# Modulation rows issued by ScalarE into a ring of four, instead of by SP into a ring of two

## The chip, the cores and the metric

One Trainium2 chip. The program runs on all 8 cores, each doing the same work on its own order of the tokens, with no communication between them. The metric is device time in microseconds of the slowest core.

## The reference

One layer of a hybrid decoder trunk on x (1 x 512 x 1024) with a condition c (1 x 1024), float32:

```
c_act = silu(c)
mod = c_act @ ada_w + ada_b                  # 1024 -> 9*1024
sh1, sc1, gt1, sh2, sc2, gt2, sh3, sc3, gt3 = split(mod)
h = rms(x) * (1 + sc1) + sh1
x = x + 0.5 * gt1 * ((silu(h @ w_gate) * (h @ w_up)) @ w_down)     # D_FF = 2816
h = rms(x) * (1 + sc2) + sh2
x = x + gt2 * mixer(h)         # two kinds of attention, gates, out projection
h = rms(x) * (1 + sc3) + sh3
x = x + 0.5 * gt3 * swiglu_2(h)
y = rms_final(x)
```

## The kernel before, in words

Every core computes the first feed-forward network (FFN1), the keys and the values for all 512 tokens, and everything behind that for its own 64 tokens. The weights come as one stream of slots of 128 x 2048 float32 (1 MB), numbered by n. In FFN1, slot 2i holds the gate columns and slot 2i+1 the up columns of turn i (`GU_IT` = 11 turns, so n = 0 to 21); n = 22 to 33 are the twelve slots of the down product, s = n - 22, of which every third (s = 2, 5, 8, 11) is of 1536 columns only.

Precision is kept by splitting: ScalarE writes a rounded copy of a slot (`hi(n)`, line 477, tile `whi_lo`), VectorE the rest (`lo(n)`, line 671, tile `raw_lo`, in place of `raw`), and TensorE makes three matmuls per product of blocks (`mm3`, lines 1070 to 1072). A slot of gate or up so is 8 x 2 x 3 = 48 matmuls of 512 columns ("product n"), a slot of 1536 columns 36. The first four slots (`LEAD`) come by another way, in the prologue. From n = 4 on a slot lands in one of three raw buffers and is split into one of three `whi` buffers; both are free when `slot_used` says that product n-3 is done.

Product n ends with an increment of `slot_used`. After a gate product ScalarE applies Silu to its two banks (line 525); after the up product VectorE multiplies (line 776), ScalarE writes the rounded copy of `hid` (line 530) and VectorE its rest (line 779).

Beside this the kernel computes `mod` on VectorE: a row block s of the transposed `ada_w`, 128 x 1024 (0.5 MB, here a "modulation row"), is multiplied with silu(c) and summed (`ada_block(s)`, line 713). The first 16 row blocks belong to the prologue; the other 56 (`N_ADA`) go through `ada_ring`, five for each turn: two between `lo(2i+3)` and the product of the turn, three behind `lo(2i+4)`; the last six lie between the down slots. They end before the second norm needs them.

The order on each engine is written out by hand, and each engine takes its instructions in that order. All transfers are issued by SP (`load(n)`, line 359, for weights, and `rows(s)`, line 387, for modulation rows, which waits for `ada_used`, the count of sums done). In a turn SP's program reads: five rows, `load(2i+5)`, `load(2i+6)`. ScalarE's reads: two Silus, `hi(2i+3)`, two copies of hid, `hi(2i+4)`. VectorE's reads: `lo(2i+3)`, two sums, two products, two rests of hid, `lo(2i+4)`, three sums.

Of the kernel before, what the change touches and what calls it, by code (L numbers as in the profile page):

```python
# [26 lines left out]
P = 128  # L27
D = 1024
T = 512
KC = D // P  # L30
# [16 lines left out]
SLOT = 2048  # L47
VF = GW + FH
WIDE = KC * VF
GU_IT = DFF // 256  # L50
DOWN_PARTS = ((0, 8), (8, 8), (16, 6))
N_FFN1 = 2 * GU_IT + 4 * len(DOWN_PARTS)
# [14 lines left out]
LEAD = 4  # L67
HALF = T // 2

TAIL_BANKS = ((2, 3), (4, 5))  # L70
N_ADA = 9 * KC - 2 * KC


def slot_sizes():
# [24 lines left out]
def build(nc, xt_in, cols_in, c_in, fb_in, ones_in, const_in, sel_in, ada_t, w_in, out):  # L99
    with ExitStack() as ctx:  # L100
        def sb(name, shape, dt=F32, where=ctx):
            return where.enter_context(nc.sbuf_tensor(name, shape, dt))

        def twice(name, shape, dt=F32, where=ctx):

            first = ExitStack()
            a_ = sb(name, shape, dt, where=first)
            first.close()
            return a_, sb(name + "_lo", shape, F32R, where=where)

        def sem(name):
            return ctx.enter_context(nc.semaphore(name))
# [18 lines left out]
        ffn1 = ExitStack()  # L131
# [5 lines left out]
        lead_hi = sb("lead_hi", [P, KC, LEAD * 256], F32R, where=pro)  # L137
        pro.close()
        hid1 = sb("hid1", [P, 2, FB, T], F32R, where=ffn1)
        ada_ring = sb("ada_ring", [P, 2, D], where=ffn1)  # L140
        c_row = sb("c_row", [P, D], where=ffn1)
        ffn1.close()


        post = ExitStack()
        raw_x = [twice(f"rawx{s}", [P, WIDE], where=post) for s in range(3)]
        mixed = ExitStack()
        h2 = sb("h2", [P, 2, KC, T], F32R, where=mixed)
        mixed.close()
# [5 lines left out]
        fv = sb("fv", [P, TB, FOXW], where=fox_v)  # L155
        fox_v.close()
        raw_v = twice("rawv", [P, SLOT], where=post)
        raw_y = [twice(f"rawy{s}", [P, WIDE], where=post) for s in range(2)]

        attention = ExitStack()  # L160
        before = ExitStack()
# [50 lines left out]
        x_landed = [sem(f"x_landed{k}") for k in range(KC)]  # L212
        data_landed, const_landed = sem("data_landed"), sem("const_landed")
        pro_landed = [sem(f"pro_landed{j}") for j in range(len(ada_pro))]
        ada_landed = [sem(f"ada_landed{s}") for s in range(2)]
        cact_ready, q_zero = sem("cact_ready"), sem("q_zero")
        sq_ready, sq_used, ss_done, var_ready, ln_ready, std_ready = (
            sem("sq_ready"), sem("sq_used"), sem("ss_done"), sem("var_ready"), sem("ln_ready"), sem("std_ready"))
        pro_summed, ada_used, mod_ready = sem("pro_summed"), sem("ada_used"), sem("mod_ready")
# [54 lines left out]
        def raw_of(n):  # L274
            return raw_all[raw_index[n]][0][:, 0:SIZES[n]]
# [16 lines left out]
        def landed(n):  # L292

            return landed_at[n]
# [7 lines left out]
        def slot(m):  # L302
            return N_FFN1 + m
# [16 lines left out]
        def gate_bank(i):  # L320

            return 4 * (i % 2)
# [7 lines left out]
        def half(e):  # L330
            return slice(e * HALF, (e + 1) * HALF)
# [22 lines left out]
        @block.sync  # L354
        def _(sp):
            def load(n):
                if raw_free[n]:
                    sp.wait_ge(*raw_free[n])
                sp.dma_start(raw_of(n), w_in[OFFSETS[n]:OFFSETS[n + 1]].rearrange("(p c) -> p c", p=P)).then_inc(landed(n)[0], 16)

            sp.dma_start(cols[:, :], cols_in).then_inc(data_landed, 16)
            sp.dma_start(ones_ident[:, :], ones_in).then_inc(data_landed, 16)
            def ada_rows(k):
                if k >= len(ada_pro):
                    sp.wait_ge(pro_summed, k + 1 - len(ada_pro))
                j = k % len(ada_pro)
                sp.dma_start(ada_pro[j][:, :, :], ada_t.rearrange("(j k p) r -> p j k r", j=9, p=P)[:, 0:2, k, :]).then_inc(pro_landed[j], 16)

            def lead_part(k):
                at = k * P * LEAD * 256  # L370
                sp.dma_start(lead_raw[:, k, :], w_in[at:at + P * LEAD * 256].rearrange("(p c) -> p c", p=P)).then_inc(lead_landed[k], 16)

            sp.dma_start(c_row[:, :], c_in).then_inc(c_landed, 16)
            for k in range(KC):
                sp.dma_start(xT[:, k, :], xt_in[:, k, :]).then_inc(x_landed[k], 16)
            for j in (1, 0):
                sp.dma_start(ada_pro[0][:, j, :], ada_t[j * D:j * D + P, :]).then_inc(first_rows[j], 16)
            for k in range(KC):
                lead_part(k)
                if k + 1 < KC:  # L380
                    ada_rows(k + 1)
            def rows(s):
                if s >= 2:
                    sp.wait_ge(ada_used, s - 1)
                else:
                    sp.wait_ge(pro_summed, KC)
                sp.dma_start(ada_ring[:, s % 2, :], ada_t[(2 * KC + s) * P:(2 * KC + s + 1) * P, :]).then_inc(ada_landed[s % 2], 16)

            for n in range(LEAD, LEAD + 3):
                load(n)  # L390
            rows(0)
            rows(1)
            for i in range(1, GU_IT):
                for j in range(5):
                    rows(5 * i - 3 + j)
                load(2 * i + 5)
                load(2 * i + 6)
            for n in range(2 * GU_IT + 5, N_FFN1):
                if n - 2 * GU_IT - 5 + 5 * GU_IT - 3 < N_ADA:
                    rows(n - 2 * GU_IT - 5 + 5 * GU_IT - 3)  # L400
                load(n)
            for m in LOADS[:7]:
                load(slot(m))

            sp.wait_ge(slot_used, N_FFN1)
            sp.dma_start(const[:, :], const_in).then_inc(const_landed, 16)
            sp.dma_start(sel[:, :], sel_in).then_inc(const_landed, 16)
            sp.dma_start(fbias[:, :], fb_in).then_inc(const_landed, 16)
            for m in LOADS[7:]:
                load(slot(m))  # L410
            for h in range(2):
                sp.wait_ge(y_out, h + 1)
                sp.dma_start(out[:, half(h)], tmpA[:, 1, half(h)]).then_inc(out_done, 16)
            sp.wait_ge(out_done, 32)
# [55 lines left out]
        def _(act):  # L470
            def hi(n):

                act.wait_ge(*landed(n))
                free = hi_free(n)
                if free:
                    act.wait_ge(*free)
                act.activation(hi_of(n), raw_of(n), ACT.Copy).then_inc(split_hi, 1)  # L477
# [13 lines left out]
            def std_of(r, dst, var):  # L491
                act.wait_ge(var_ready, r + 1)
                act.activation(dst, var, ACT.Sqrt).then_inc(std_ready, 1)

            act.wait_ge(c_landed, 16)
            act.activation(c_row[:, :], c_row[:, :], ACT.Silu).then_inc(cact_ready, 1)
            act.wait_ge(data_landed, 32)
# [6 lines left out]
            def lead_part(k):  # L504

                act.wait_ge(lead_landed[k], 16)
                act.activation(lead_hi[:, k, :], lead_raw[:, k, :], ACT.Copy).then_inc(lead_rounded, 1)
# [4 lines left out]
            for k in range(KC):  # L512
                act.wait_ge(pro_ready, k + 1)
                norm_hi(0, k)
                if k == 0:
                    act.activation(tmpB[:, 0, :], banks[6][:, :], ACT.Copy).then_inc(rstd_copied, 1)
                if k + 1 < KC:
                    lead_part(k + 1)
            hi(LEAD)
            for i in range(GU_IT):  # L520
                for f in range(2):
                    act.wait_ge(slot_used, 2 * i + 1)
                    if i:
                        act.wait_ge(up_free, 2 * i - 1 + f)
                    act.activation(tmpA[:, f, :], banks[gate_bank(i) + f][:, :], ACT.Silu).then_inc(gate_free, 1)
                if i:
                    hi(2 * i + 3)
                for f in range(2):
                    act.wait_ge(up_free, 2 * i + f + 1)
                    act.activation(hid1[:, 0, 2 * i + f, :], tmpB[:, f, :], ACT.Copy).then_inc(hid_hi_ready, 1)  # L530
                if i:
                    hi(2 * i + 4)

            def squares(b):
                act.wait_ge(x_updated, b + 1)
# [13 lines left out]
            for s in range(12):  # L549
                n = 2 * GU_IT + s  # L550
                if s % 3 == 2 and s < 11:
                    squares(2 * (s // 3))
                    squares(2 * (s // 3) + 1)
                if n + 3 < N_FFN1:
                    hi(n + 3)
            hi(slot(M_FK))
            hi(slot(M_FK + 1))
            tail_squares(0)
# [100 lines left out]
        def _(dve):  # L659
# [51 lines left out]
            def ada_sum(w_, at):  # L711

                return dve.scalar_tensor_tensor(out=w_, in0=w_, scalar=1.0, in1=c_row[:, :], op0=ALU.mult, op1=ALU.mult,  # L713
                                                accum_out=mod[:, at:at + 1])

            def ada_block(s):
                dve.wait_ge(ada_landed[s % 2], 16 * (s // 2 + 1))
                ada_sum(ada_ring[:, s % 2, :], 2 * KC + s).then_inc(ada_used, 1)

            def pro_sum(k, j):  # L720

# [67 lines left out]
            for s in range(12):  # L789
                n = 2 * GU_IT + s  # L790
# [19 lines left out]
                if s == 9:  # L810
                    dve.wait_ge(ada_used, N_ADA)
                    rest = mod[:, 3 * KC:9 * KC]
# [240 lines left out]
            for i, (width, _) in enumerate(CHUNKS):  # L1053
# [4 lines left out]
                n = width // 256 - 2  # L1058
# [487 lines left out]
```

## Time and profile before

| | us |
|---|---|
| median of the 3 runs shown | 674.94 |
| the runs | 657.24 to 704.6 |
| the profiled execution | 656.71 |
| its span on the slowest core (6) | 654.9 |
| spans of the eight cores | 638.2 to 654.9 |

The profiled execution is one run of its own; its span is from the first to the last instruction of the slowest core, and 1.8 us of its time lie outside. Rows below are of core 6 unless they say otherwise.

### The profile page before, as it was taken

What the parts mean: (1) busy time and instruction counts of PE and PEld (TensorE: products, weight loads), DVE (VectorE), ACT (ScalarE), POOL (GpSimd) and SP (SyncE); (2) the same over time, 40 slices, a digit from 0 to 9 for tenths busy, and PEclk for the clock granted to TensorE, in tenths of its full rate; (3) what the DMA queues carried; (4) which work ended last, traced back from release to release, by engine and by line L of the source; (5) the groups of instructions that cost most, each with busy time, mean ns of one, the idle gap of its engine ahead of it and who ended that gap; (6) DMA issues with size and microseconds to landing.
All of it is one profiled execution on the core that took longest, in us unless ns stands there. A gap on an engine that the chain in (4) does not pass through costs nothing.

```text
span 654.9 us, 7293 instructions; the slowest of 8 cores (638.2 to 654.9 us)
## 1 busy us (share of the span) xinstructions
PE 590.2 (90%) x3066; PEld 454.0 (69%) x3066; DVE 305.8 (47%) x469; ACT 163.4 (25%) x194; POOL 45.0 (7%) x59
## 2 busy tenths in 40 slices
PE   0699999798977988889879999999999999879995
PEld 0488888677866867778658888996786788433363
DVE  2898536274372552743653423565225646240003
ACT  5334413122131231221321321333124232020001
POOL 0131000000000000000000000000991000000000
PEclk9999999979989899899889999999999999979998
DMA  8999154635535456355372323747999464999991
GB/s 225 332 325 310 44 166 150 224 129 207 191 127 213 140 214 224 129 216 216 98 304 80 145 81 124 312 155 240 329 337 340 174 256 138 323 329 341 352 403 58
DMA packets 27488, 142.49 MB, mean 218 GB/s; under 512 B 3216, under 2 KB 3600, under 8 KB 17216
## 3 DMA queue, kind: packets, MB, share of 16 engines
q1 hardware_dynamic: 27456, 142.03, 61.8%
q8 instruction: 24, 0.39, 0.3%
q14 instruction: 8, 0.07, 0.0%
HBM read 141.75 MB, written 0.26 MB: 217 GB/s over the span
## 4 chain that ended last, share of the span: by engine, by line
PE 52%; DMA 18%; DVE 15%; ACT 8%; issue 5%; SPq 1%; DVEq 0%; ACTq 0%
PE bank L1070 11%; PE bank L1071 11%; PE bank L1072 11%; PE bank L1174 10%; DMA raw<-in_w_stream 10%; DVE ada_ring L713 7%; DMA ada_ring<-in_ada_t 7%; ACT whi_lo L477 6%; PE bank L1184 4%; DVE raw_lo L671 4%; DMA xT<-in_xt 1%; DVE tmpB L776 1%; ACT hid L530 1%; PE bank L1260 1%; PE bank L1193 1%
## 5 line engine op out<-in xcount | busy, mean ns | idle before, releaser
L1070 PE MATMUL bank<-h,whi_lo 128*128 128x512 f32 (+1 forms) x336 | 132.3, 394 | 20.9 <-DVE raw_lo L671 20.8
L671 DVE TENSOR_TENSOR raw_lo<-raw,whi_lo 128x2048 fp32r<-128x2048 f32 (+1 forms) x33 | 73.4, 2227 | 145.6 <-ACT whi_lo L477 145.6
L1071 PE MATMUL bank<-h,whi_lo 128*128 128x512 f32 (+1 forms) x336 | 131.0, 390 | 0.0
L1072 PE MATMUL bank<-h,raw_lo 128*128 128x512 f32 x288 | 115.6, 401 | 0.0
L477 ACT ACTIVATE whi_lo<-raw 128x2048 fp32r<-128x2048 f32 (+1 forms) x33 | 61.3, 1857 | 202.0 <-DMA raw<-in_w_stream 196.8
L1070 PEld LDWEIGHTS bank<-h,whi_lo 128*128 128x128 f32 x336 | 65.1, 194 | 38.3 <-DVE raw_lo L671 23.8
L1070 PE MATMUL bank<-hid,whi_lo 128*128 128x512 f32 (+1 forms) x220 | 79.1, 359 | 7.2 <-DVE raw_lo L671 7.2
L713 DVE SCALAR_TENSOR_TENSOR ada_ring<-ada_ring,c_row 128x1024 f32<-128x1024 f32 x56 | 66.8, 1220 | 32.2 <-DMA ada_ring<-in_ada_t 32.2
L1071 PE MATMUL bank<-hid,whi_lo 128*128 128x512 f32 (+1 forms) x220 | 78.5, 357 | 0.0
L1072 PE MATMUL bank<-hid,raw_lo 128*128 128x512 f32 (+1 forms) x220 | 78.4, 357 | 0.0
L1071 PEld LDWEIGHTS bank<-h,whi_lo 128*128 128x128 f32 x336 | 65.0, 194 | 12.6
L1072 PEld LDWEIGHTS bank<-h,raw_lo 128*128 128x128 f32 x288 | 55.8, 194 | 12.6
L1070 PEld LDWEIGHTS bank<-hid,whi_lo 128*128 128x128 f32 x220 | 42.6, 193 | 14.2 <-DVE raw_lo L671 8.0
L1071 PEld LDWEIGHTS bank<-hid,whi_lo 128*128 128x128 f32 x220 | 42.5, 193 | 6.0
L1072 PEld LDWEIGHTS bank<-hid,raw_lo 128*128 128x128 f32 x220 | 42.4, 193 | 6.1
L1070 PE MATMUL bank<-whi_lo,h 128*128 128x256 f32 (+2 forms) x112 | 34.3, 306 | 0.0
L1072 PE MATMUL bank<-whi_lo,h 128*128 128x256 f32 (+2 forms) x112 | 33.3, 298 | 0.0
L1070 PE MATMUL bank<-h,lead_hi 128*128 128x512 f32 x64 | 26.2, 410 | 2.8 <-DVE h L708 2.8
L434 POOL MEMSET q_dil<- 128x768 f32 x1 | 1.0, 953 | 398.0 <-DVE h L708 398.0
L530 ACT ACTIVATE hid<-tmpB 128x512 fp32r<-128x512 f32 x22 | 13.5, 632 | 53.5 <-DVE tmpB L776 53.5
L1071 PE MATMUL bank<-h,lead_hi 128*128 128x512 f32 x64 | 26.1, 408 | 0.0
L1072 PE MATMUL bank<-h,lead_lo 128*128 128x512 f32 x64 | 25.9, 405 | 0.0
(261 smaller groups left out, 726.0 us busy)
## 6 DMA issues: line engine op xcount, KB each, us to landing
raw<-in_w_stream SPq DMA_DIRECT2D x41, 1024.0 KB, 7.8
ada_ring<-in_ada_t SPq DMA_DIRECT2D x56, 512.0 KB, 4.4
rawz<-in_w_stream SPq DMA_DIRECT2D x8, 1024.0 KB, 6.4
ada_pro<-in_ada_t SPq DMA_DIRECT2D x7, 1024.0 KB, 10.2
rawx<-in_w_stream SPq DMA_DIRECT2D x6, 1024.0 KB, 8.7
rawy<-in_w_stream SPq DMA_DIRECT2D x6, 1024.0 KB, 9.6
rawh<-in_w_stream SPq DMA_DIRECT2D x6, 1024.0 KB, 22.4
lead<-in_w_stream SPq DMA_DIRECT2D x8, 512.0 KB, 11.9
```

The costliest lines, as they stand in the source:

```text
L477: act.activation(hi_of(n), raw_of(n), ACT.Copy).then_inc(split_hi, 1)
L530: act.activation(hid1[:, 0, 2 * i + f, :], tmpB[:, f, :], ACT.Copy).then_inc(hid_hi_ready, 1)
L671: dve.tensor_tensor(lo_of(n), raw_of(n), hi_of(n).bitcast(F32), ALU.subtract).then_inc(split_done, 1)
L713: return dve.scalar_tensor_tensor(out=w_, in0=w_, scalar=1.0, in1=c_row[:, :], op0=ALU.mult, op1=ALU.mult, accum_out=mod[:, at:at + 1])
L776: dve.tensor_tensor(tmpB[:, f, :], banks[gate_bank(i) + 2 + f][:, :], tmpA[:, f, :], ALU.mult).then_inc(up_free, 1)
L1070: pe.matmul(out_, a[0], b[0], start=first, stop=False)
L1071: pe.matmul(out_, a[0], b[1], start=False, stop=False)
L1072: return pe.matmul(out_, a[1], b[0], start=False, stop=last)
L1174: last = pe.matmul(banks[bank][s * OWN:(s + 1) * OWN, 0:w_], src[:, k, :], raw_of(n)[:, c0:c0 + w_], start=k == k_first, stop=k == k_last)
L1184: last = pe.matmul(banks[(0, 5)[h]][s * OWN:(s + 1) * OWN, 0:HALF], src[:, k, :], raw_of(n)[:, c0:c0 + HALF], start=k == 0, stop=k == nk - 1)
L1193: last = pe.transpose(banks[bank][:, f * P:(f + 1) * P], src[:, (f0 + f) * P:(f0 + f + 1) * P], ident)
L1260: last = pe.matmul(bank[:, col:col + P], v, pt[:, b * P:(b + 1) * P], start=b == 0, stop=b == len(vs) - 1)
```

## The change

`rows` moves from SP's program into ScalarE's. SP's loop becomes one plain loop over the slots. ScalarE issues rows 0 to 3 behind the prologue's last block, then in turn 1 rows 4 and 5, and from turn 2 on three rows behind `hi(2i+3)` and two behind `hi(2i+4)`; the last five stand behind the splits of the down slots. The ring has four buffers (`ADA_RING`), with a semaphore for each, and a row waits for the sum four before it. To make room, five buffers of the later stage (`raw_x`, `raw_y`) lose 64 columns each that no slot in them used.

```diff
+ADA_RING = 4
...
-        ada_ring = sb("ada_ring", [P, 2, D], where=ffn1)
+        ada_ring = sb("ada_ring", [P, ADA_RING, D], where=ffn1)
...
-        raw_x = [twice(f"rawx{s}", [P, WIDE], where=post) for s in range(3)]
+        raw_x = [twice(f"rawx{s}", [P, SLOT], where=post) for s in range(3)]
...
-        raw_y = [twice(f"rawy{s}", [P, WIDE], where=post) for s in range(2)]
+        raw_y = [twice(f"rawy{s}", [P, SLOT], where=post) for s in range(2)]
...
-        ada_landed = [sem(f"ada_landed{s}") for s in range(2)]
+        ada_landed = [sem(f"ada_landed{s}") for s in range(ADA_RING)]
...
-            def rows(s):
-                if s >= 2:
-                    sp.wait_ge(ada_used, s - 1)
-                else:
-                    sp.wait_ge(pro_summed, KC)
-                sp.dma_start(ada_ring[:, s % 2, :], ada_t[(2 * KC + s) * P:(2 * KC + s + 1) * P, :]).then_inc(ada_landed[s % 2], 16)
-
-            for n in range(LEAD, LEAD + 3):
-                load(n)
-            rows(0)
-            rows(1)
-            for i in range(1, GU_IT):
-                for j in range(5):
-                    rows(5 * i - 3 + j)
-                load(2 * i + 5)
-                load(2 * i + 6)
-            for n in range(2 * GU_IT + 5, N_FFN1):
-                if n - 2 * GU_IT - 5 + 5 * GU_IT - 3 < N_ADA:
-                    rows(n - 2 * GU_IT - 5 + 5 * GU_IT - 3)
+            for n in range(LEAD, N_FFN1):
                 load(n)
...
+            def rows(s):
+
+                if s >= ADA_RING:
+                    act.wait_ge(ada_used, s - ADA_RING + 1)
+                act.dma_start(ada_ring[:, s % ADA_RING, :], ada_t[(2 * KC + s) * P:(2 * KC + s + 1) * P, :]).then_inc(ada_landed[s % ADA_RING], 16)
+
...
+            for r in range(ADA_RING):
+                rows(r)
             hi(LEAD)
...
                 if i:
                     hi(2 * i + 3)
+                if i >= 2:
+                    for r in range(5 * i - 4, 5 * i - 1):
+                        rows(r)
...
                 if i:
                     hi(2 * i + 4)
+                    for r in range(5 * i - 1, 5 * i + 1):
+                        rows(r)
...
                 if n + 3 < N_FFN1:
                     hi(n + 3)
+                if 5 * GU_IT - 4 + s < N_ADA:
+                    rows(5 * GU_IT - 4 + s)
...
-                dve.wait_ge(ada_landed[s % 2], 16 * (s // 2 + 1))
-                ada_sum(ada_ring[:, s % 2, :], 2 * KC + s).then_inc(ada_used, 1)
+                dve.wait_ge(ada_landed[s % ADA_RING], 16 * (s // ADA_RING + 1))
+                ada_sum(ada_ring[:, s % ADA_RING, :], 2 * KC + s).then_inc(ada_used, 1)
```

SP's queue, from the end of the prologue into turn 2 (raw0 to raw2 are the three weight buffers). Before:

```order
L359 DMA raw1<-in_w_stream 128x2048
L359 DMA raw2<-in_w_stream 128x2048
L387 DMA ada_ring<-in_ada_t 128x1024 [waits pro_summed] x2
L387 DMA ada_ring<-in_ada_t 128x1024 [waits ada_used] x5
L359 DMA raw0<-in_w_stream 128x2048 [waits slot_used]
L359 DMA raw1<-in_w_stream 128x2048 [waits slot_used]
```

And now:

```order
L360 DMA raw1<-in_w_stream 128x2048
L360 DMA raw2<-in_w_stream 128x2048
L360 DMA raw0<-in_w_stream 128x2048 [waits slot_used]
L360 DMA raw1<-in_w_stream 128x2048 [waits slot_used]
L360 DMA raw2<-in_w_stream 128x2048 [waits slot_used]
```

The rows are gone from between the slots, and each slot waits for its buffer alone.

ScalarE's queue from the split of slot 6 in turn 1 to the split of slot 8 in turn 2. Before:

```order
L477 ACTIVATE whi2_lo<-raw2 128x2048 [waits raw_landed2]
L525 ACTIVATE tmpA<-bank0 128x512 [waits up_free,slot_used]
L525 ACTIVATE tmpA<-bank1 128x512 [waits up_free,slot_used]
L477 ACTIVATE whi0_lo<-raw0 128x2048 [waits slot_used,raw_landed0]
L530 ACTIVATE hid1<-tmpB 128x512 [waits up_free] x2
L477 ACTIVATE whi1_lo<-raw1 128x2048 [waits slot_used,raw_landed1]
```

And now:

```order
L460 ACTIVATE whi2_lo<-raw2 128x2048 [waits raw_landed2]
L482 DMA ada_ring<-in_ada_t 128x1024 [waits ada_used] x2
L516 ACTIVATE tmpA<-bank0 128x512 [waits up_free,slot_used]
L516 ACTIVATE tmpA<-bank1 128x512 [waits up_free,slot_used]
L460 ACTIVATE whi0_lo<-raw0 128x2048 [waits slot_used,raw_landed0]
L482 DMA ada_ring<-in_ada_t 128x1024 [waits ada_used] x3
L524 ACTIVATE hid1<-tmpB 128x512 [waits up_free] x2
L460 ACTIVATE whi1_lo<-raw1 128x2048 [waits slot_used,raw_landed1]
```

Two issues now stand ahead of the Silus and three ahead of the copies of hid, and each waits for a sum of VectorE.

## Rows read from the trace of the kernel before

**Rows 1.** The page: the span, busy time by engine, granted clock in 40 slices.
```profile
span 654.9 us, 7293 instructions; the slowest of 8 cores (638.2 to 654.9 us)
PE 590.2 (90%) x3066; PEld 454.0 (69%) x3066; DVE 305.8 (47%) x469; ACT 163.4 (25%) x194; POOL 45.0 (7%) x59
...
PEclk9999999979989899899889999999999999979998
```

**Rows 2.** TensorE's waits from 60 to 430 us: total, times, longest.
```profile
PE bank L1070 <- DVE raw_lo L671: 28.0, 9, 4.4
```

**Rows 3.** Windows of TensorE: length, busy (count), granted clock, DMA share, GB/s.
```profile
60.00:125.00 65.00, 65.00 (x286) 1.00 0.44 143
125.00:340.00 215.00, 187.02 (x769) 0.95 0.52 188
340.00:350.00 10.00, 10.00 (x31) 0.69 0.20 69
350.00:430.00 80.00, 80.00 (x453) 1.00 0.40 152
```

**Rows 4.** The chain of work, 157 to 186 us: start, length, what.
```profile
158.79 2.37 DVE ada_ring L713 x4
161.16 0.61 DVE tmpB L776
...
168.33 4.48 DMA ada_ring<-in_ada_t
...
174.47 5.87 DMA raw<-in_w_stream
...
180.36 1.92 ACT whi_lo L477
...
184.51 2.36 DVE ada_ring L713 x3
```

**Rows 5.** Waits over the span, SP's queue and the engines.
```profile
SPq L387 <- DVE ada_ring L713: 245.0, 52, 18.1
...
ACT whi_lo L477 <- DMA raw<-in_w_stream: 196.8, 17, 16.2
...
DVE ada_ring L713 <- DMA ada_ring<-in_ada_t: 32.2, 10, 4.0
```

**Rows 6.** TensorE, two matmuls behind gaps: start, duration, idle time before.
```profile
131.92 0.79 PE L1070 MATMUL bank<-h,whi_lo 128*128 128x512 f32 x1 [4.35 <-DVE raw_lo L671]
...
339.95 0.80 PE L1070 MATMUL bank<-hid,whi_lo 128*128 128x512 f32 x1 [3.93 <-DVE raw_lo L671]
```

**Rows 7.** ScalarE and VectorE in order of time, first turns.
```profile
61.06 1.90 ACT L477 ACTIVATE whi_lo<-raw 128x2048 fp32r<-128x2048 f32 x1
...
79.93 1.23 ACT L530 ACTIVATE hid<-tmpB 128x512 fp32r<-128x512 f32 x2 [5.25 <-DVE tmpB L776]
...
83.66 1.09 ACT L525 ACTIVATE tmpA<-bank 128x512 f32<-128x512 f32 x2 [0.69 <-PE bank L1072]
...
83.00 2.29 DVE L671 TENSOR_TENSOR raw_lo<-raw,whi_lo 128x2048 fp32r<-128x2048 f32 x1 [1.11 <-ACT whi_lo L477]
```

**Rows 8.** SP's issues of rows (whole span), and landings of slots, 80 to 345 us.
```profile
L387 SPq DMA_DIRECT2D ada_ring<-in_ada_t x56: 327/328/950, 59.3 to 365.8; - x56
...
DMA to landing us min/median/max: 3.1/4.4/8.4
...
DMA to landing us min/median/max: 5.3/7.8/10.4
```

**Rows 9.** Core 0: TensorE's wait from 60 to 430 us, and two windows.
```profile
PE bank L1070 <- DVE raw_lo L671: 19.0, 8, 4.1
...
60.00:125.00 65.00, 65.00 (x286) 1.00 0.52 171
125.00:340.00 215.00, 195.96 (x820) 0.97 0.52 184
```

**Rows 10.** SP's queue in order of time, late in the span.
```profile
608.46 7.50 SPq L359 DMA_DIRECT2D whi<-in_w_stream  x1
```

## The prediction, made blind

> **What bounds the kernel now.** The page comes first [rows 1]: the span is 654.9 us, and TensorE is busy for 90% of it. So at most the remaining 10%, and what TensorE loses while it runs at less than its full clock, is to be had. PEclk in the same group shows eights among nines in the first half, where the FFN1 stage lies. The waits of TensorE between 60 and 430 us say where it stands still: 28.0 us in 9 pieces, each ended by the same thing, a weight slot's low half that VectorE had not yet written [rows 2]. The windows beside them [rows 3] put all of it, and the loss of clock, between 125 and 340 us: 187.02 of 215 us busy at a granted clock of 0.95, then 0.69 from 340 to 350. Before and behind that TensorE is busy all the time at 1.00.
>
> Why is the low half late? The chain of work through one turn of the loop [rows 4] has no matmul in it. It goes: two modulation sums (2.37), product of gate and up (0.61 for a bank), rounded copy, split of the even slot, two sums, a wait of 4.48 us for a modulation row, that row's sum, SP, and only then the transfer of the next weight slot (5.87), its two splits (ScalarE 1.92; VectorE 2.29, which stands in [rows 7]), and round again. From one sum to the same one a turn later is 184.51 - 158.79 = 25.7 us. The reader is to see the step from VectorE's sum to SPq to DMA raw: a weight slot that was free long ago could not be fetched, since SP had five modulation rows in front of it in its queue, each waiting for a ring buffer of two. SP's own waits say it in sum: it stood in front of those rows for 245.0 us until VectorE had used a buffer [rows 5]. This is a loop of latencies, not of bandwidth: the windows show a DMA share of 0.52 where TensorE waits [rows 3].
>
> **Part 1, SP loses the 56 rows.** With nothing but weight slots in SP's queue, the transfer of slot n+3 starts when product n ends. In the stretch without waits, 60 to 125 us, 286 matmuls were under way in 65 us, one of them begun before it: 0.228 us from start to start [rows 3], so a product of 48 takes 10.95 us. Product 4 ended at 83.6 (the third Silu pair of ScalarE starts there, on TensorE's release) [rows 7]. From there to the end of product 24, the 18 products 5 to 22 and 23, then 36 matmuls of product 24, are 19 x 48 + 36 = 948 matmuls or 216.4 us, which would end at 300.0. TensorE in fact starts product 25 at 339.95 [rows 6], so 39.9 us can go. Right behind that start it works at the lower of its two levels, 1.2 of 2.4 GHz, for a part of the time (the 0.69 of [rows 3]), (1 - 0.69) x 10 = 3.1 us more. Sum: 43.0 us. The same from the windows alone: 28.0 idle, 0.05 x 215 = 10.8 of clock, 3.1: 41.9. I take 42.5.
>
> Does the clock come back? Two of the gaps stand in [rows 6]: after 4.35 us of idleness the first matmul takes 0.79 us, and after 3.93 us at 339.95 it takes 0.80, with the clock at 0.69 over the 10 us that follow. Between 60 and 125, with no gap, the clock is 1.00, on core 0 too [rows 9]. So I give back all of it together with the gaps. The loss of clock belongs to the waits here.
>
> **What is late next.** Slot n+3 must be split when product n+2 ends, which is 2 products or 21.9 us after its transfer can start. For an odd slot: landing 7.8 (median; 10.4 at most) [rows 8], ScalarE 1.9, VectorE 2.3: 12.0 to 14.6, so 7 to 10 us are left. For the even one the chain is longer, since ScalarE splits it behind the copies of hid, these wait for VectorE's product, and this now stands behind a row that was issued in the same turn. From the end of product 2i, at the worst seen: landing 10.4, split 1.9, three issues at 0.95, a row's landing 8.4 [rows 8], its sum 1.2, product and copy 1.9, splits 1.9 and 2.3: 30.9 us. Product 2i+4 needs it three products later, at 32.9. With medians (7.8, 0.33 a piece, 4.4) it is 22.5. So it is hidden, by 2 us at the worst and 10 in the middle. In the down products s = 2, 5, 8 have 36 matmuls and leave 8.2 + 10.95 = 19.2 us against 14.6 for a slot. From 350 on the queue and the work are the same as before, and TensorE is busy there already: the rest moves forward as a piece.
>
> **Part 2, ScalarE gets them.** 56 issues. SP's took 0.327 to 0.950 us [rows 8]; none on ScalarE is in the trace, so 0 to 0.95 each. In a turn that is 5 x 0.33 to 5 x 0.95, 1.6 to 4.8 us, beside two splits (3.8), two Silus (1.1) and two copies (1.2) [rows 7]: 8 to 11 us of 21.9. ScalarE now waits for transfers for 196.8 us [rows 5], and this hides them. I take nothing. The nearest place to an edge is the first: four issues stand ahead of the split of slot 4, at 61.06, and TensorE wants that slot at 72.65; the splits end at 65.3 now, and 3.8 later is 69.1. If that cover went, each issue would cost its 0.33 us.
>
> What is queued behind an issue that waits? On ScalarE a split, a copy or a Silu, and behind the Silu TensorE, which wants a bank. Row 5i-4 waits for sum 5i-8, and rows up to 5i-2 for sum 5i-6, all from VectorE's last turn. In the first turn where this counts, the low half of slot 6 is done at 85.3 [rows 7], three sums later, at 89, sum 4 is there; slot 7 lands at 83.6 + 7.8 = 91.4, and behind its split and two issues ScalarE comes to row 8, which waits for sum 4, at 94. Rows 5i-1 and 5i wait for sums 5i-5 and 5i-4, which stand ahead of the product whose copy ScalarE has just made. So these waits are over when they are reached.
>
> **Part 3, a ring of four.** It takes the 32.2 us in which VectorE waited for rows [rows 5]; VectorE then has 2 x 2.3 + 5 x 1.2 + 4 x 0.65 = 13.2 us of work in a turn of 21.9. Its two extra buffers and the smaller slots of the later stage move addresses, and I give them nothing: the same transfers wait for the same semaphores.
>
> A page speaks against all this. The Trainium skill, "DMA: Bandwidth & Descriptors", section "Rules for kernel authors", says that spreading transfers over several issuing engines does not help bandwidth, since all run on the same 16 DMA engines, and that only issue time is saved. By it alone the time would be that of before, the second rival below. The trace agrees on bandwidth (0.52 is far from full), and this rule does not bear on order within a queue, which [rows 4] shows as the cause.
>
> **The sum.** 654.9 - 42.5 = 612.4 for the slowest core; the execution took 656.7, 1.8 more, so 614.2, and 0.8 for what I took as nothing: **615**. A second core checks it: core 0 spans 638.2, waits 19.0 and runs at 0.97 in the same window, 19.0 + 0.03 x 215 = 25.5, which gives 612.7 [rows 9]. Fast and late cores come out alike, so no other core takes the end. The median of the three runs shown is 674.94, 1.028 of the profiled execution; 615 on that scale is 632.
>
> **The rivals.**
> *The gaps shrink but stay (628).* Eight cores now ask for slots in step, a landing takes more than in [rows 8], and gaps of a microsecond or two remain, or the clock's loss stays. Then only the 28.0 of idleness goes: 656.7 - 28.0 = 628.7. For it: the 2 us margin at the worst. Against: medians leave 10.
> *Nothing moves (657).* The transfers themselves were the limit, or another release takes the place of SP's order. SP's issue time, 56 x 0.33 = 18 us, lay beside waits and is worth nothing. Against: landing 5.9 us out of a turn of 25.7.
> *Slower: an issue blocks ScalarE.* Late in the trace SP's issues take long when many transfers are under way: one took 7.50 [rows 10]. If ScalarE's five a turn took 5 us each, ScalarE would need 6.1 + 25 = 31.1 us a turn against 26.2 now (21.9 and a tenth of the 42.5 us, since the 948 matmuls are ten turns), and over 10 turns the time would be 656.7 + 10 x 4.9 = 706. It decides from 3.2 us an issue (TensorE waits again) and from 4.0 us it is slower than before. Against: that one came behind a long run of slots issued one upon the other; here two or three rows and two slots are under way at a time.
>
> **How the numbers follow.** Forecast (608 to 620) 0.77; gaps stay (620 to 643) 0.11; nothing moves (within 2%) 0.07; slower 0.05. 2% is 13 us, about what a measurement of this kernel can tell from no change. Faster by over 2% is then 0.88, same 0.07, slower 0.05. Low is 615 less 7, if late cores lost more than the windows show; high takes in the second case and the scale of the median, 640. That leaves out little over 0.1.
>
> **What would show it.** Right: TensorE without waits on raw_lo from 60 to 400 us and a clock of 1.00; SP waiting for TensorE alone there; the turn at 21.9 us; product 25 at about 300; the 56 issues on ScalarE under 1 us each, and no long wait of ScalarE for sums. Wrong: turns of 24 us or more (landing grew), issues over 3 us, or a clock under 1.00 without gaps ahead of it. Then the forecast fails by the same amount, since all of it hangs on this one stage.

## The result, and the profile after

The changed kernel takes 627.85 us (median of 4 runs, 627.65 to 628.25). Against the kernel before on the same chips the ratio is 0.954, with a 95% interval of 0.951 to 0.957: 4.6% faster. Two of the four executions of the kernel before (674.94 and 704.6 us) fell in a slower state that this program shows now and then, and the ratio leaves them out. The time is inside the prediction's range of 608 to 640, and 13 us over its 615; it lies outside the 608 to 620 that the forecast's own 0.77 stood for. The profiled execution took 627.91 us; its slowest core is now core 1.

The head of the page, beside [rows 1]:

```profile
span 626.1 us, 7293 instructions; the slowest of 8 cores (613.0 to 626.1 us)
...
PE 589.0 (94%) x3066; PEld 450.7 (72%) x3066; DVE 305.5 (49%) x469; ACT 166.1 (27%) x194; POOL 44.7 (7%) x59
...
PEclk9999999999999999999999999999999999688886
...
PE 93%; DVE 4%; DMA 1%; issue 1%; ACT 0%; SPq 0%; DVEq 0%; ACTq 0%
```

The last line is the chain that ended last: TensorE for 93% of it, where it was 52% before, and transfers for 1%, where they were 18%. The eights of the first half are gone from PEclk, and new ones stand at its end.

TensorE had no wait at all between 60 and 500 us, on any core, where [rows 2] had 28.0 us. Its windows on core 1, as in [rows 3]:

```profile
60.00:125.00 65.00, 65.00 (x286) 1.00 0.69 187
125.00:340.00 215.00, 215.00 (x941) 1.00 0.66 197
340.00:350.00 10.00, 10.00 (x46) 1.00 0.32 105
350.00:430.00 80.00, 79.88 (x593) 1.00 0.75 228
```

Busy 215 of 215 us, at 1.00. The waits of SP's queue, as in [rows 5]; the line with the sums is gone, and SP waits for TensorE:

```profile
SPq L360 <- PE bank L1070: 377.8, 40, 36.5
```

ScalarE and its queue in the first turns (compare [rows 7]), then issues and landings of rows and of slots ([rows 8]):

```profile
61.65 2.09 ACTq L482 DMA_DIRECT2D ada_ring<-in_ada_t  x4
63.78 1.92 ACT L460 ACTIVATE whi_lo<-raw 128x2048 fp32r<-128x2048 f32 x1 [1.43 <-DMA raw<-in_w_stream]
...
90.87 1.92 ACT L460 ACTIVATE whi_lo<-raw 128x2048 fp32r<-128x2048 f32 x1 [6.09 <-DMA raw<-in_w_stream]
90.88 1.31 ACTq L482 DMA_DIRECT2D ada_ring<-in_ada_t  x3
```

```profile
L482 ACTq DMA_DIRECT2D ada_ring<-in_ada_t x56: 333/440/1351, 61.6 to 328.3; - x56
...
DMA to landing us min/median/max: 3.2/5.4/11.8
...
L360 SPq DMA_DIRECT2D raw<-in_w_stream x21: 327/328/328, 83.7 to 300.7; - x21
...
DMA to landing us min/median/max: 5.1/7.9/11.0
```

An issue costs ScalarE 0.44 us in the median and the three of a turn start at 90.88, with the split just begun: ScalarE's queue issues while its datapath still works on the split in front. So the issues lie beside that work and delay little. The four at the start do stand in front of something: the split of slot 4 starts at 63.78, when they are through, 2.7 us later than in [rows 7]. That is inside the 3.8 us that the prediction allowed there. The first and the last slot of the stretch are issued when products 4 and 24 end: 83.7 and 300.7 us.

Where are the 13 us? Both traces have one instruction that marks the end of the FFN1 stage, GpSimd's clearing of `q_dil`, released by the last block of the second norm. Before on core 6, then now on core 1:

```profile
L434 POOL MEMSET q_dil<- x1: 953/953/953, 457.7 to 457.7; 128x768 f32 x1
...
L417 POOL MEMSET q_dil<- x1: 953/953/953, 414.2 to 414.2; 128x768 f32 x1
```

It starts at 457.7 us in the trace before (core 6) and at 414.2 here (core 1): 43.5 us earlier. From there to the end of the span it took 654.9 - 457.7 = 197.2 us before, 626.1 - 414.2 = 211.9 now on core 1, and 615.3 - 415.5 = 199.8 now on core 3. The tail of some cores has become longer. TensorE in windows of the tail, core 1 and then core 3:

```profile
530.00:538.00 8.00, 6.21 (x49) 0.85 1.00 338
547.00:615.00 68.00, 68.00 (x361) 0.81 0.81 273
```

```profile
530.00:538.00 8.00, 6.79 (x60) 1.00 0.99 325
547.00:615.00 68.00, 60.35 (x385) 0.95 0.83 282
```

Core 1 holds a granted clock of 0.81, between the two levels of 1.2 and 2.4 GHz, from 531 us to the end of its work; only around the pause near 540 us it is lower still, as it is on core 3. Core 3 has no such stretch: its 0.95 is the restart at the lower level and the end of its work. 0.19 of 68 us is 12.9 us, an estimate, beside 12.1 us between the two cores' tails. Cores 0, 1, 6 and 7 have it (mean clocks 0.965 to 0.967, spans 623.8 to 626.1), cores 2 to 5 have not (0.989 to 0.991, 613.0 to 615.5). It starts between 530 and 533 us on all four, each by its own clock, in the out projection, and in every execution it is whole pairs (0 and 1, 2 and 3, and so on), but other pairs each time.

### The profile page after: what moved, and what is told of

It reads as the page before. It is cut to its first block, busy times and chain, and to the rows that moved or that the text cites. A ratio compares the mean times of both kernels' runs of the same rounds, so it can differ in the third digit from the quotient of the medians.

```text
span 626.1 us, 7293 instructions; the slowest of 8 cores (613.0 to 626.1 us)
## 1 busy us (share of the span) xinstructions
PE 589.0 (94%) x3066; PEld 450.7 (72%) x3066; DVE 305.5 (49%) x469; ACT 166.1 (27%) x194; POOL 44.7 (7%) x59
## 4 chain that ended last, share of the span: by engine, by line
PE 93%; DVE 4%; DMA 1%; issue 1%; ACT 0%; SPq 0%; DVEq 0%; ACTq 0%
PE bank L1068 24%; PE bank L1069 23%; PE bank L1070 23%; PE bank L1172 12%; PE bank L1182 5%; DMA xT<-in_xt 1%; PE bank L1258 1%; PE bank L1191 1%; PE bank L1229 1%; DVE tmpB L740 1%; PE bank L1331 1%; PE bank L1240 1%; DVE tmpA L699 1%; DVE h L706 1%; PE bank L1094 0%
## 5 line engine op out<-in xcount | busy, mean ns | idle before, releaser
L1069 PE MATMUL bank<-h,whi_lo 128*128 128x512 f32 (+1 forms) x336 | 128.8, 383 | 0.0
L1068 PE MATMUL bank<-h,whi_lo 128*128 128x512 f32 (+1 forms) x336 | 128.6, 383 | 0.1
L1070 PE MATMUL bank<-h,raw_lo 128*128 128x512 f32 x288 | 111.7, 388 | 0.0
L1068 PE MATMUL bank<-hid,whi_lo 128*128 128x512 f32 (+1 forms) x220 | 76.6, 348 | 0.0
L1069 PE MATMUL bank<-hid,whi_lo 128*128 128x512 f32 (+1 forms) x220 | 76.6, 348 | 0.0
L1070 PE MATMUL bank<-hid,raw_lo 128*128 128x512 f32 (+1 forms) x220 | 75.8, 345 | 0.0
L1068 PEld LDWEIGHTS bank<-h,whi_lo 128*128 128x128 f32 x336 | 63.1, 188 | 14.7 <-issue 1.0
L1069 PEld LDWEIGHTS bank<-h,whi_lo 128*128 128x128 f32 x336 | 63.2, 188 | 11.4
L1070 PEld LDWEIGHTS bank<-h,raw_lo 128*128 128x128 f32 x288 | 54.1, 188 | 12.1
L1068 PEld LDWEIGHTS bank<-hid,whi_lo 128*128 128x128 f32 x220 | 41.3, 188 | 5.9
L1069 PEld LDWEIGHTS bank<-hid,whi_lo 128*128 128x128 f32 x220 | 41.4, 188 | 5.0
```

The costliest lines, as they stand in the source:

```text
L1068: pe.matmul(out_, a[0], b[0], start=first, stop=False)
L1069: pe.matmul(out_, a[0], b[1], start=False, stop=False)
L1070: return pe.matmul(out_, a[1], b[0], start=False, stop=last)
```

## Experiments

Each was timed beside the kernel before, on the same chip. The lowered clock is the thing studied in most of them, so medians here are over all executions. The experiments from the first to the control ran on one chip, those with 4 and 8 clears and the zeros on a second, those with 1 and 2 clears on a third, and the last two on a fourth.

### The ring alone, rows on SP

```diff
-        ada_ring = sb("ada_ring", [P, 2, D], where=ffn1)
+        ada_ring = sb("ada_ring", [P, 4, D], where=ffn1)
...
-                if s >= 2:
-                    sp.wait_ge(ada_used, s - 1)
+                if s >= 4:
+                    sp.wait_ge(ada_used, s - 3)
```

The buffers' semaphores go with it, and the smaller buffers of the later stage that make the room.

> The kernel before with one part of the change: a ring of four (and the smaller buffers that make room), but the rows stay in SP's queue, five of them ahead of every two weight slots. Theory: what counts is when the weight transfer is released. The last of the five rows now waits for the first of the three sums behind lo(2i+4) and not for the third, so the loop of latencies loses two sums and the wait for a row, 25.7 - 2.4 - 4.5 = 18.8 us a turn (21 with landings of 7.8), under TensorE's 21.9: no or few waits of TensorE, turns of 21.9 us, the time that of the changed kernel, 628, within 6 us. Rival: the queue is what counts, and five rows ahead of each pair of slots keep TensorE waiting, 640 to 657. A third question is the tail: TensorE's granted clock of 0.81 from 530 us on in some cores of the changed kernel. If it comes from rows on ScalarE it is absent here; if from the smaller buffers, or from all cores reaching the out projection together and without gaps before it, it is here as well.

627.38 us (6 executions, 626.66 to 628.58), against 656.49 before on that chip. TensorE waited for nothing from 60 to 400 us. SP's waits on its slowest core, and the landing of the rows:

```profile
SPq L359 <- PE bank L1072: 216.5, 30, 15.6
SPq L387 <- DVE ada_ring L713: 120.3, 30, 16.2
...
DMA to landing us min/median/max: 3.3/8.9/10.9
```

SP still stands in front of rows for 120.3 us, half of the 245.0 of [rows 5], and it costs nothing, since the last of the five is now released two sums and a landing earlier. So the gain needs no second queue. The tail at 0.81 is here too (pair 4 and 5, 0.967), so it does not come from issues on ScalarE. The smaller buffers are in every version here, also in those below that keep their clock, so they are not enough to make it.

### The queue alone, a ring of two

```diff
-ADA_RING = 4
+ADA_RING = 2
...
-            for r in range(ADA_RING):
+            for r in range(2):
                 rows(r)
...
-                if i >= 2:
-                    for r in range(5 * i - 4, 5 * i - 1):
+                if i:
+                    for r in range(max(5 * i - 4, 2), max(5 * i - 1, 4)):
                         rows(r)
```

> The changed kernel with a ring of two: rows on ScalarE, each waiting for the sum two before it, rows 2 and 3 moved into turn 1. Theory (release of the weight transfers by SP alone counts, and the ring is spare): ScalarE waits some 6 us a turn for sums, VectorE waits for rows again, but the even slot's chain stays near 23 us against 32.9 and TensorE does not wait; 628, within 4 us. Rival (the ring of four is needed, since ScalarE's splits and Silus now queue behind a wait for a sum): TensorE waits on raw_lo again, 1 to 4 us a turn, 640 to 665.

627.94 us (6 executions, 627.25 to 628.62). TensorE waited for nothing in the stretch, although both helpers waited a good deal:

```profile
DVE ada_ring L711 <- DMA ada_ring<-in_ada_t: 43.9, 14, 6.7
ACT tmpA L516 <- DVE ada_ring L711: 40.6, 8, 5.1
```

VectorE waits for rows longer than before the change (43.9 against 32.2 us), and ScalarE's Silus stand behind waits for sums for 40.6 us. Neither reaches TensorE. Either half of the change is enough by itself, and the second half adds nothing.

### Odd cores late, and the control

The changed kernel, with a small addition; `flag` is an input of each core. The control has 0 for all.

```diff
+            sp.wait_ge(go, 1)
             sp.dma_start(cols[:, :], cols_in).then_inc(data_landed, 16)
...
+            pool.dma_start(flag[:, :], flag_in).then_inc(flag_landed, 16)
+            pool.wait_ge(flag_landed, 16)
+            late = pool.value_load(flag[0:1, 0:1], min_val=0, max_val=1)
+            with pool.If(late > 0):
+                for j in range(15):
+                    pool.memset(q_dil[:, :, :], 0.0).then_inc(padded, 1)
+                    pool.wait_ge(padded, j + 1)
+            pool.memset(q_fox[:, 0:1, 0:1], 0.0).then_inc(go, 1)
+            pool.wait_ge(go, 1)
...
-        maps.append({"xt": np.ascontiguousarray(xt), "const": constants_of(core), **shared})
+        maps.append({"xt": np.ascontiguousarray(xt), "const": constants_of(core), "flag": np.array([[core % 2]], np.int32), **shared})
```

> The changed kernel, with cores 1, 3, 5, 7 starting their first transfer some 15 us late (GpSimd loads a number that is 1 on these cores and 0 on the others, and clears a tile 15 times if it is 1; SP waits for it). Nothing else differs. Theory A, in step: the granted clock of 0.81 in the tail comes when all eight cores enter the out projection within 2 us of one another. Then it is gone or rare here: mean clocks of 0.99 on all cores, even cores at 614 to 618, odd ones at 629 to 633, time 631 to 635. Theory B, no gaps: it comes of TensorE being busy without a break for 450 us. Then pairs of cores show 0.81 as before: odd cores that have it end at 641 to 644.

> Control for the run with late cores: the same program with the number 0 on every core, so that no core waits, and all start in step some 2 to 3 us later than in the changed kernel (loading the number). Both theories: 0.81 in the tail on some pairs of cores, time 628 + 2 to 3 = 630 to 632. If the tail is at 1.00 here, the load and the branch disturb the comparison and the run with late cores tells nothing.

Odd cores late: 630.23 us (4 executions, 628.46 to 631.06), mean clocks 0.988 to 0.992 on every core of every execution; even cores end at 611.6 to 614.4, odd ones at 625.4 to 629.3. Control: 631.22 us (629.75 to 631.6), with one or two pairs at 0.965 to 0.967 each time; loading the number costs 3 us. So TensorE being busy without a break for 450 us is not enough to lower the clock: the late cores are as dense. What differs is when the cores reach a place, beside one another.

Distance pays at the start as well. Core 0 makes its first matmul at 17.94 us in the changed kernel and at 20.72 in the control, but at 18.15 with the odd cores late; SP's eight transfers of x, issued at the same time in both runs with the number, land in 5.9 us (median) there against 8.4 in the control. Some 2.6 of the 3 us for the number come back.

### How late, and which cores

The same addition with 4 or 8 clears on the odd cores, and with 8 on cores 2, 3, 6 and 7 (`core // 2 % 2`), which keeps the two cores of a pair in step.

> The changed kernel with cores 1, 3, 5, 7 late by 4 clears instead of 15, some 4 us. Theory A (the granted clock of 0.81 comes of entering the out projection in step): if 4 us of distance are enough, all cores end at 0.99, the odd ones at 613 + 4 + 1 = 618, time 619 to 621, faster than the changed kernel by 7. If the distance must be longer than the dense stretch before the pause at 535 us (some 8 us), pairs at 0.81 remain and the time is 628 to 634. Theory B (no gaps) has already failed on the run with 15.

> The same with 8 clears, some 7.5 us. Theory A with distance enough: clocks of 0.99, odd cores at 621 to 622, time 623 to 625. Otherwise 0.81 in some pairs, 630 to 636.

> The same 8 clears, but on cores 2, 3, 6, 7, so that the two cores of a pair (which show 0.81 together) stay in step and pairs are apart. If the number of cores of the chip or die that enter together is what counts, this is as good as the odd cores late (623 to 625, clock 0.99). If each pair is judged by itself, the pairs keep 0.81 as often as in the changed kernel, 628 to 636.

| run | median | lowest to highest | mean clock of a core |
|---|---|---|---|
| odd late, 4 clears | 621.51 | 621.15 to 622.81 (4) | 0.991 to 0.992 |
| odd late, 8 clears | 625.06 | 624.68 to 625.42 (4) | 0.988 to 0.992 |
| pairs late, 8 clears | 652.69 | 634.34 to 667.04 (6) | 0.889 to 0.991 |

With 4 clears every core keeps its clock and the late ones end at 617.7 to 621.0 us: the kernel is faster than the changed one (0.945 of before, interval 0.942 to 0.949). With pairs apart and their members together, each of the six executions has lowered pairs, against none of the eight of the other two runs on that chip. The fastest, 634.34 us with three pairs at 0.971, is what was expected if each pair is judged by itself; the other five took 648.79 to 667.04, with a pair at 0.927 or less in each. Cores 0 and 1 of the profiled one, at a mean clock of 0.926, lose it at another place as well. Windows of core 0:

```profile
35.00:200.00 165.00, 165.00 (x634) 0.82 0.56 199
215.00:530.00 315.00, 314.88 (x1782) 1.00 0.65 211
```

The lowered clock begins at about 42 us, some 13 us behind the first dense matmul, holds to 201 us and ends with no pause of TensorE: 0.18 x 165 = 30 us. So 8 clears between pairs do not help, and 8 within them do. It is not all: cores 0 and 1 start their dense stage 0.6 us apart here (29.30 and 29.89 us) as in the changed kernel (26.94 and 26.33), which loses nothing in that stage.

Then still less distance:

> The run with odd cores late by 4 clears, with 2 clears (some 2 us). What the runs so far leave: the two cores of a pair (0 and 1, 2 and 3, ...) must not enter the out projection within 2 us of each other. If 2 clears are enough, clocks of 0.99 everywhere, odd cores at 617, time 619 to 620, which would be the fastest version; if not, some pairs at 0.966 and 628 to 632.

> The same with one clear (1 us). The natural distance of the odd cores in the changed kernel is 0 to 2 us and does not protect them, so I expect this to fall back at least in some runs: pairs at 0.966, 628 to 631. If it holds, 618 to 619.

646.50 us (630.63 to 650.48, 6 executions) with two clears, 650.26 (630.27 to 653.03, 6) with one. Three of these twelve executions took 630.27 to 631.52 us, as the control does, with pairs at 0.968 to 0.972; the other nine are worse, with a pair at 0.922 to 0.944, which I had not expected of either. First matmuls of the dense stage in their profiled executions start 2.0 to 3.4 us apart within a pair (two clears) and 0.1 to 2.3 (one), counted on each core's own clock; with 4 clears 5.3 to 7.0. The traces do not show when each core was launched, so the true distances are not known, and why 1 or 2 clears on the odd cores should do harm stays open. So does whether they do: among the versions that carry the change or a half of it, mean clocks of 0.944 or less showed only on this chip and on that of the zeros and of the late pairs, and the changed kernel was not timed beside any of these runs. The chip is a rival that nothing here excludes for this larger loss. It is excluded for the loss in the tail, since the control and the last experiment compare on one chip.

### Zeros in the tail

The out projection and the second feed-forward network get zeros for weights, so this leaves their products out of the output:

```diff
+    w_o, w_gate2, w_up2, w_down2 = (np.zeros_like(w) for w in (w_o, w_gate2, w_up2, w_down2))
     s += rows2(w_b) + rows2(w_a) + halves_first(w_o, (0, 1, 4, 5, 2, 3, 6, 7))
```

> The changed kernel with zeros in place of the weights of the out projection and of the second feed-forward network; all instructions and transfers stay, the output leaves out these products. All cores stay in step. If the 0.81 is a matter of the power that the work draws, it is gone: all cores at 611 to 616 and 0.99, time 615 to 618. If it follows from activity (instructions, columns) alone, the time stays 628 with pairs at 0.81.

Two of four executions took 613.99 and 615.14 us with 0.990 to 0.991 on all cores, though in step; no core showed 0.965 to 0.967. The other two took 634.03 and 634.17 us, each with one pair at 0.943 to 0.944, a loss of some 20 us. They were not profiled, so its place is not shown; its size is not that of the tail. The instructions being the same, this speaks for the data having a say in the tail's clock, as they would if power counted. It is not shown: there are four executions, the changed kernel was not timed beside them, two of them lost clock all the same, and no run measured power.

### The changed kernel again, and both findings together

> The changed kernel itself, beside the next one on the same chip. 627 to 629, in every run at least one pair of cores at a mean clock of 0.966 and the others at 0.99.

> The rows on SP with a ring of four (the first experiment) and the odd cores late by 4 clears (the fifth). If the distance between the cores of a pair is what keeps the clock, and the queue of the rows has nothing to do with it, this is 620 to 623 with 0.99 on all cores, 5 to 7 us ahead of the changed kernel on the same chip.

On one chip: the changed kernel 627.57 us (6 executions), rows on SP with a ring of four and odd cores late by 4 clears 622.05 (620.50 to 622.76, 4 executions; 0.947 of before, 0.945 to 0.950). The distance works without ScalarE's queue. One execution of the changed kernel ended at 617.15 us, and it is the only one without a lowered pair: all cores at 0.988 to 0.991, spans 610.4 to 615.4. So without the lowered clock the forecast of 615 was 2 us off.

## Why the prediction was right, and where it was off

- **The loop of latencies was the bound, and SP's order made it.** Shown from two sides: take the rows out of SP's queue, or only release the last of them earlier, and TensorE's 28.0 us of waits are gone.
- **The sum for the stage.** Product 24 was to end at 300.0; SP issues behind it at 300.7. 42.5 us were to go, and the mark of GpSimd moved by 43.5, from core 6 before to core 1 now.
- **The clock comes back with the gaps.** 1.00 from 60 to 500 us on core 1, as forecast. The Trainium skill ("TensorE: Matmul & The Clock Gate", Part 1) says that long waits of TensorE return it to the lower rate; the gaps and the clock going together, from 28.0 us and 0.95 to none and 1.00 between 125 and 340 us, agree with that.
- **ScalarE takes the issues for nothing.** They took 0.33 to 1.35 us on core 1 against the bound of 0.95, and landings went up to 11.8 and 11.0 us against 8.4 and 10.4, more than my worst case for the even slot had (30.9 + 0.4 x 3 + 3.4 + 0.6 = 36.1 if all of it met in one turn, over the 32.9 allowed). It did not meet: TensorE never waited, and ScalarE has no wait for a sum in the trace, as forecast. The bound was too narrow, the conclusion held.
- **The ring of four** was said to take VectorE's waits for rows, and did (32.2 to 1.6 us). The ring-of-two run shows that this was worth nothing.
- **"The rest moves forward as a piece" and "no other core takes the end" failed.** The rest moved forward, and in some pairs of cores it ran at a granted clock of 0.81 from the out projection to the end, 12.9 us. The check with core 0 was what misled: it rightly said that all cores would come out alike, and I took that for good news alone. Before, the two cores of a pair passed GpSimd's mark 11.5 to 13.8 us apart (440.6 and 453.2 us on cores 0 and 1), since the loop of latencies turned at another pace on each; now it is 0.3 to 1.5 us (413.9 and 414.2). None of the rivals named this; that the time is near the 628.7 of the first one is chance, as its mechanism, gaps or a clock that stays low in the first stage, did not occur. It is in part luck, too, that the range holds the time: its upper part was there for that rival and for the scale of the median.
- **The rule that spoke against it** (the Trainium skill, "DMA: Bandwidth & Descriptors") is borne out by the ring of four on SP: 627.38 us there and 627.85 with ScalarE's queue, so the second issuing engine bought nothing. What was bought is the earlier release.
- **A clock of 0.81 in the tail.** The Trainium skill ("TensorE: Matmul & The Clock Gate", Part 1) tells of a limit of current that takes a whole die to 13/16 once a third core of it starts dense matmuls. The 0.81 agrees with 13/16, and the zeros run, as far as it goes, with the dependence on data that the page states. The rest does not hold here: in the profiled execution eight cores ran dense from 60 to 500 us at 1.00, and the lowered clock came in pairs of cores.

## What to carry to other kernels

Read a wait chain for the queue in it: a transfer that is late because others stand in front of it needs an earlier release, by any means, and the cheapest (here two more buffers and no new queue) is as good as the rest. When a change makes all cores equally fast, look at what they then do at the same moment, and compare the granted clock stage by stage on every core, not its mean on one.

## What the runs showed of the hardware

- A granted clock of 0.81 is held for some 85 us in the tail, over a pause of TensorE, or for some 160 us in the first stage, by whole pairs of neighbouring cores. Its mark in the tail, a mean clock of 0.964 to 0.967 on a pair, showed in 21 of 22 executions of the three kernels whose cores run in step (the changed one and its two halves), and in none of 16 with the odd cores 4 or more clears late.
- With the odd cores some 14 us behind, the even ones get their first transfers sooner: the eight of x, 128 x 512 each, landed in 5.4 to 6.1 us (medians of the four cores), and in 7.6 to 8.4 with all in step.
- ScalarE's queue issues a transfer in 0.33 to 1.35 us, while the activation ahead of it is still running.
